# A two-layer decoder trunk on one core: the first two feed-forward pairs of layer 0 take x times norm weight and scale, and the inverse root and the shift enter their sums

### What is the reference?

```python
def rmsnorm(x, gain):
    y = xf * lax.rsqrt(jnp.mean(xf * xf, axis=-1, keepdims=True) + NORM_EPS)
    return y * gain
def modulate(h, shift, scale):
    return h * (1 + scale[:, None, :]) + shift[:, None, :]
def swiglu(h, w_up, w_down):
    gate, up = jnp.split(h @ w_up, 2, axis=-1)
    return (jax.nn.silu(gate) * up) @ w_down
# per layer
mod = c_act @ w_ada[l] + b_ada[l]
sh1, sc1, g1, sh2, sc2, g2, sh3, sc3, g3 = jnp.split(mod, N_MOD, axis=-1)
h = modulate(rmsnorm(x, norm_ffn1[l]), sh1, sc1)
x = x + 0.5 * g1[:, None, :] * swiglu(h, ffn1_w_up[l], ffn1_w_down[l])
# then the mixer and a second feed-forward, each behind its own modulate(rmsnorm(x))
```

### What does the change do?

Layer 0's pairs 0 and 1 now run on x times gain, without inverse root and shift; pair 2 runs tile by tile on the normed, shifted x as pair 0 did before, in two other PSUM banks, and pair 3 follows it. The gate and value sums of pairs 0 and 1 are multiplied by the inverse root, and the shift's product, which TensorE makes from raw copies of the two pairs' weights (`kept`), is added. x comes in four blocks, each ahead of one scale block; TensorE sums four of the scale's eight column tiles (six before) and none of the shift's (four before), VectorE the others. Pairs 0 to 2 and the first two modulation jobs leave the loop over layers and stand written out ahead of it. The diff's core:

```diff
+            for n in range(2 * KT):
+                if n < TT:
+                    sp.dma_start(xtok[:, n, :], x[0, P * n:P * (n + 1), :]).then_inc(x_in[n], 16)
+                if n == KT - 1:
+                    load(0, 0, up_v[0][0, 0, 0])
+                first_block(n)
+                if n == KT - 1:
+                    load(0, 1, up_v[0][0, 1, 0])
+                if n == KT + TT - 1:
+                    for s in range(2):
+                        load(1, s, up_v[0][0, s, 1])
+            sp.wait_ge(xt_ps, 2 * TT)
+            sp.wait_ge(ssq_done, TT)
+            for p in range(2):
+                for s in range(2):
+                    sp.dma_start(kept[p][s].rearrange("p (k c) -> p k c", c=P), up_v[0][0, s, p]).then_inc(kept_in[p][s], 16)
+            for s in range(2):
+                load(2, s, up_v[0][0, s, 2])
...
...
+                scaled_hi(0, k)
+            def first_layers_pairs():
...
+                split_weights(1, 0, UP_UNIT)
+                split_weights(1, 1, UP_UNIT)
+                act.wait_ge(rb_ready, 1)
+                act.activation(rstd_row, pO[:, :], ACT.Copy).then_inc(row_ready, 1)
+                split_weights(2, 0, UP_UNIT)
+                act.wait_ge(first_mod, 1)
+                hi(0, 1)
+                split_weights(2, 1, UP_UNIT)
+                hi(2, 3, 4, 5, 6, 7)
+                load_job(0, FIRST_JOBS)
+                gate(0)
+                split_weights(3, 0, UP_UNIT)
+                rest(0)
+                split_weights(3, 1, UP_UNIT)
+                gate(1)
+                rest(1)
+                act.wait_ge(unit_done, 2 * 2 + 3)
+                act.wait_ge(bank_free[1], 3)
+                act.activation(side, pair_banks[2][0], ACT.Silu).then_inc(bank_free[0], 1)
+                act.wait_ge(bank_free[1], 4)
+                act.activation(Ahi[:, 2, :], work, ACT.Copy).then_inc(act_hi, 1)
+                load_job(0, FIRST_JOBS + 1)
...
             dve.wait_ge(c_done, 1)
-            for k in range(FIRST_AHEAD):
+            for k in range(KT):
+                if k == KT - 1:
+                    split_weights(0, 0, UP_UNIT)
+                    dve.wait_ge(cols_ps, 1)
+                    dve.tensor_copy(vcols[:, :], pS[:, 0:64 + 2 * MOD_TILES]).then_inc(cols_done, 1)
                 first_sum(k, scale_acc, first_raw[k][:, SCALE_PE * P:], scale_sum)
-            for k in range(KT - len(ACT_COPIES)):
-                dve.wait_ge(xt_ps, k + 1)
-                dve.tensor_copy(XV[:, k, :], pA[k % 2][:, :]).then_inc(xt_done, 1)
-            rstd_of(TT, 1.0 / D, ssq_done, TT, sums=ssq)
-            for k in range(FIRST_AHEAD, KT):
-                first_sum(k, scale_acc, first_raw[k][:, SCALE_PE * P:], scale_sum)
-                if k > FIRST_AHEAD:
-                    x_normed(k - FIRST_AHEAD - 1)
-            dve.wait_ge(cols_ps, 1)
-            dve.tensor_copy(vcols[:, :], pS[:, 0:64 + 2 * MOD_TILES]).then_inc(cols_done, 1)
             dve.wait_ge(cols_done, 1)
-            first_columns(pM[:, 2:4, :].rearrange("p a t -> p (a t)")[:, 0:SCALE_PE * P], SCALE_PE, KT, pA[0], KT, scale_col).then_inc(scale_mod, 1)
+            first_columns(pM[:, 2, :], SCALE_PE, KT, pS[:, 240:240 + KT - SCALE_PE], KT, scale_col).then_inc(scale_mod, 1)
             dve.wait_ge(scale_mod, 1)
             gain_of(0, "ffn1", 0)
             for k in range(KT):
-                first_sum(KT + k, shift_sum, first_raw[(KT + k) % FIRST_BUFS][:, 0:(KT - SHIFT_PE) * P], shift_sum_done)
-                if k < FIRST_AHEAD + 1:
-                    x_normed(KT - FIRST_AHEAD - 1 + k)
-                elif k < FIRST_AHEAD + 3:
-                    split_weights(0, k - FIRST_AHEAD - 1, UP_UNIT)
-            dve.wait_ge(first_used, 2 * KT)
-            diag = first_diag[:, 0:SHIFT_PE * P].rearrange("p (m c) -> p m c", c=P)
-            st.mark(dve.tensor_tensor(diag, pM[:, 1, :].rearrange("p (m c) -> p m c", c=P), ident.unsqueeze(1).broadcast_to([P, SHIFT_PE, P]), ALU.mult))
-            dve.wait_ge(first_col, 1)
-            dve.tensor_tensor(mod[:, 0:KT - SHIFT_PE], pA[1][:, 0:KT - SHIFT_PE], vcols[:, 64:64 + KT - SHIFT_PE], ALU.add).then_inc(first_mod, 1)
-            st.wait()
-            st.mark(dve.reduce_sum(first_red[:, 0:SHIFT_PE], diag, AX.X))
-            st.wait()
-            dve.tensor_tensor(mod[:, KT - SHIFT_PE:KT], first_red[:, 0:SHIFT_PE], vcols[:, 64 + KT - SHIFT_PE:64 + KT], ALU.add).then_inc(first_mod, 1)
-            dve.wait_ge(first_mod, 2)
-            for k in range(KT):
-                hi, lo = normalised("ffn1", k)
-                dve.wait_ge(split_hi, k + 1)
-                dve.scalar_tensor_tensor(lo, xn[:, k, :], mod[:, k:k + 1], hi.bitcast(F), ALU.add, ALU.subtract).then_inc(split_lo, 1)
+                dve.wait_ge(gain_ready, 1)
+                scaled_lo(0, k)
+                if k == TT - 1:
+                    split_weights(0, 1, UP_UNIT)
+            def shift_block(k):
+                first_sum(KT + k, shift_sum, first_raw[(KT + k) % FIRST_BUFS], shift_sum_done)
+            shift_block(0)
+            split_weights(1, 0, UP_UNIT)
+            shift_block(1)
+            rstd_of(TT, 1.0 / D, ssq_done, TT, sums=ssq)
+            shift_block(2)
+            split_weights(1, 1, UP_UNIT)
+            for k in range(3, KT):
+                shift_block(k)
...
+                def gate(p):
+                    dve.wait_ge(shift_ps, p + 1)
+                    dve.tensor_copy(shift_col[:, 2 * p:2 * p + 2], first_sums[p]).then_inc(shift_cols, 1)
+                    dve.wait_ge(unit_done, 2 * p + 3)
+                    dve.wait_ge(act_lo, p + 1)
+                    dve.tensor_tensor(work, pair_banks[p][0][:, :], rstd_row, ALU.mult).then_inc(scaled, 1)
+                def value(p):
+                    dve.wait_ge(unit_done, 2 * p + 4)
+                    dve.wait_ge(bank_free[0], p + 2)
+                    dve.wait_ge(shift_cols, p + 1)
+                    st.mark(dve.tensor_tensor(work, pair_banks[p][1][:, :], rstd_row, ALU.mult))
+                    st.wait()
+                    dve.scalar_tensor_tensor(work, work, shift_col[:, 2 * p + 1:2 * p + 2], side, ALU.add, ALU.mult).then_inc(bank_free[1], 1)
+                def rest(p):
+                    dve.wait_ge(act_hi, p + 1)
+                    dve.tensor_tensor(Alo[:, p, :], work, Ahi[:, p, :].bitcast(F), ALU.subtract).then_inc(act_lo, 1)
+                dve.wait_ge(row_ready, 1)
+                tile(0)
+                tile(1)
+                split_weights(2, 0, UP_UNIT)
+                dve.wait_ge(first_col, 1)
+                dve.tensor_tensor(mod[:, 0:KT], pS[:, 0:KT], vcols[:, 64:64 + KT], ALU.add).then_inc(first_mod, 1)
+                dve.wait_ge(first_mod, 1)
+                tile(2)
+                lo(0)
+                tile(3)
+                lo(1)
+                split_weights(2, 1, UP_UNIT)
+                tile(4)
+                lo(2)
+                tile(5)
+                lo(3)
+                tile(6)
+                lo(4)
+                tile(7)
+                lo(5)
+                lo(6)
+                lo(7)
+                gate(0)
+                split_weights(3, 0, UP_UNIT)
+                value(0)
+                rest(0)
+                split_weights(3, 1, UP_UNIT)
+                gate(1)
+                value(1)
+                rest(1)
+                dve.wait_ge(unit_done, 2 * 2 + 4)
+                dve.wait_ge(bank_free[0], 4)
+                dve.wait_ge(act_lo, 3)
+                dve.tensor_tensor(work, side, pair_banks[2][1], ALU.mult).then_inc(bank_free[1], 1)
+                dve.wait_ge(act_hi, 3)
+                dve.tensor_tensor(Alo[:, 2, :], work, Ahi[:, 2, :].bitcast(F), ALU.subtract).then_inc(act_lo, 1)
+                for n in range(2):
+                    ada_sum_job(0, FIRST_JOBS + n, n)
...
+            for t in range(TT):
+                pe.wait_ge(x_in[t], 16)
+                for h in range(2):
+                    if t >= 2:
+                        pe.wait_ge(xt_act, 2 * (t - 2) + h + 1)
+                    for k in range(4):
+                        last = pe.transpose(pair_banks[t % 2][h][:, P * k:P * (k + 1)], xtok[:, t, P * (4 * h + k):P * (4 * h + k + 1)], ident)
+                    last.then_inc(xt_ps, 1)
+                first_rows(t, scale_rows)
...
+            def kept_columns(p, s):
+                pe.wait_ge(kept_in[p][s], 16)
+                for k in range(KT):
+                    last = pe.matmul(first_sums[p][:, s:s + 1], kept[p][s][:, P * k:P * (k + 1)], mod[:, k:k + 1], start=(k == 0), stop=(k == KT - 1))
+                return last
+            def first_layers_pairs():
+                pe.wait_ge(xt_act, 2 * TT)
+                idle(pair_banks[1][0], 1)
+                pe.wait_ge(scale_sum, 1)
+                first_columns(pS[:, 240:240 + KT - SCALE_PE], KT - SCALE_PE, scale_acc).then_inc(scale_col, 1)
+                idle(pair_banks[1][0], 3)
+                for s in range(2):
```

(178 more changed lines are left out.)

14 lines of the change are left out of this document (4 added, 10 removed).

### Where does the old version spend its time?

One profiled execution on the slowest core, in us unless ns is written; L12 is line 12 of the kernel. 1 busy time (PEld: TensorE's weight loads), 2 busy tenths in 40 slices (PEclk: granted clock), 3 DMA queues, 4 the chain that ended last, 5 costly groups with the idle time before them and its releaser, 6 DMA issues.

```text
span 2509.4 us, 35621 instructions
## 1 busy us (share of the span) xinstructions
PE 2475.7 (99%) x11468; PEld 2016.0 (80%) x11468; DVE 1500.9 (60%) x2297; ACT 872.8 (35%) x1326; POOL 209.1 (8%) x151
## 2 busy tenths in 40 slices
PE   7999999999999999999999999999999999999998
PEld 5888888877788878888878888887777888788887
DVE  5777778677644477533457677877775445633332
ACT  3322233555423342223332223345553323331332
POOL 0023002000000040000130000210100002200001
PEclk9999999999999999999999999999999999999999
DMA  7665664322233336433336656532222343333332
GB/s 249 195 185 175 190 182 146 86 59 59 59 92 126 101 97 197 125 104 96 101 94 193 192 168 199 168 111 82 59 59 63 97 133 93 88 106 88 96 105 80
DMA packets 488340, 307.30 MB, mean 122 GB/s; under 512 B 8936, under 2 KB 480312, under 8 KB 487608
## 3 DMA queue, kind: packets, MB, share of 16 engines
q1 hardware_dynamic: 420240, 238.73, 32.1%
q10 hardware_dynamic: 68008, 67.48, 8.4%
HBM read 299.89 MB, written 6.29 MB: 122 GB/s over the span
## 4 chain that ended last, share of the span: by engine, by line
PE 95%; DVE 2%; issue 1%; ACT 1%; DMA 0%; DVEq 0%; SPq 0%; ACTq 0%
PE ps_proj L1598 28%; PE ps_proj L1600 28%; PE ps_proj L1599 28%; PE ps_mid L1868 1%; PE ps_mid L1764 1%; PE ps_mid L1815 1%; PE ps_o L1785 1%; PE ps_mid L1816 1%; PE ps_mid L1817 1%; PE ps_mid L1772 1%; PE ps_mid L1860 1%; DMA sb_scratch<-in_x 0%; PE ps_small L1592 0%; DVE sb_scratch L1017 0%; ACT sb_w_hi L568 0%
## 5 line engine op out<-in xcount | busy, mean ns | idle before, releaser
L1598 PE MATMUL ps_proj<-sb_a_hi,sb_w_hi 128*128 128x512 f32 x1908 | 745.0, 390 | 2.1 <-ACT sb_scratch L681 1.7
L1600 PE MATMUL ps_proj<-sb_a_hi,sb_w_lo 128*128 128x512 f32 x1908 | 742.5, 389 | 0.0
L1599 PE MATMUL ps_proj<-sb_a_lo,sb_w_hi 128*128 128x512 f32 x1908 | 742.4, 389 | 0.0
L568 ACT ACTIVATE sb_w_hi<-sb_raw 128x1024 fp32r<-128x1024 f32 (+1 forms) x388 | 430.9, 1111 | 853.8 <-PE ps_proj L1600 820.5
L943 DVE TENSOR_TENSOR sb_w_lo<-sb_raw,sb_w_hi 128x1024 fp32r<-128x1024 f32 (+1 forms) x388 | 513.6, 1324 | 325.7 <-ACT sb_w_hi L568 317.9
L1598 PE MATMUL ps_proj<-sb_h_hi,sb_w_hi 128*128 128x512 f32 x1212 | 481.3, 397 | 5.9 <-DVE sb_h_lo L1025 3.9
L1600 PE MATMUL ps_proj<-sb_h_hi,sb_w_lo 128*128 128x512 f32 x1212 | 473.7, 391 | 0.0
L1599 PE MATMUL ps_proj<-sb_h_lo,sb_w_hi 128*128 128x512 f32 x1212 | 473.4, 391 | 0.0
L1598 PEld LDWEIGHTS ps_proj<-sb_a_hi,sb_w_hi 128*128 128x128 f32 x1908 | 358.3, 188 | 78.5 <-ACT sb_scratch L681 3.0
L1599 PEld LDWEIGHTS ps_proj<-sb_a_lo,sb_w_hi 128*128 128x128 f32 x1908 | 358.4, 188 | 74.9 <-issue 0.5
L1600 PEld LDWEIGHTS ps_proj<-sb_a_hi,sb_w_lo 128*128 128x128 f32 x1908 | 358.2, 188 | 74.1
(11 more groups left out here) (210 smaller groups left out, 1826.1 us busy)
## 6 DMA issues: line engine op xcount, KB each, us to landing
sb_raw<-in_ffn_w_up SPq DMA_DIRECT2D x176, 512.0 KB, 3.9
sb_scratch<-in_w_ada ACTq DMA_DIRECT2D x128, 512.0 KB, 4.1
sb_raw<-in_w_in SPq DMA_DIRECT2D x100, 512.0 KB, 3.8
sb_raw<-in_ffn_w_down SPq DMA_DIRECT2D x64, 704.0 KB, 4.5
sb_raw<-in_w_branch_swa SPq DMA_DIRECT2D x16, 512.0 KB, 3.6
sb_raw<-in_w_branch_ret SPq DMA_DIRECT2D x16, 512.0 KB, 3.6
sb_raw<-in_w_out SPq DMA_DIRECT2D x16, 512.0 KB, 3.5
sb_scratch<-in_w_ada SPq DMA_DIRECT2D x10, 512.0 KB, 7.4
```

Of the source, the lines that this page charges most:

```text
L568: act.activation(Whi[s][:, 0:n], raw[s][:, 0:n], ACT.Copy).then_inc(hi_ready, 1)
L1598: pe.matmul(bank, Whi[s][:, w], hi, start=first, stop=False)
L1599: pe.matmul(bank, Whi[s][:, w], lo, start=False, stop=False)
L1600: return pe.matmul(bank, Wlo[s][:, w], hi, start=False, stop=last)
```

### How fast was the old version?

| | |
|---|---|
| time, median of 3 runs | 2507.38 us (2506.31 to 2508.29) |
| the profiled execution: time, span | 2511.2 us, 2509.4 us |
| granted TensorE clock, mean of the span | 0.995 of full speed |
| TensorE busy, share of the span | 99% |
| VectorE busy | 60% |
| ScalarE busy | 35% |
| chain that ended last, share of TensorE | 95% |

### What was predicted before the run?

Outside the first 46 us TensorE's products were taken to set the time; pair 4 starting 2 us later plus 1 us of slow matmuls gave 2507.4 + 3 = 2510.5 us, range 2504 to 2516.

### Faster or slower?

The kernel now needs 0.52% more time.

The changed kernel is slower: a median of 2522.1 us (2518.61 to 2524.17, six runs) against 2506.86 us for the kernel before in the same rounds; the ratio is 1.0052, 95% interval 1.0041 to 1.0062, some 13 us. The prediction was 2510.5 us with a range to 2516.

The account below looks back on a forecast made before the run.

Parts of the forecast that it names:

- The earlier start: Pairs 0 and 1 on TensorE: gain at 26 us, first low half at 27.5, so products start 18 us earlier.
- The tail: New block's end on VectorE: drains 11 us, two modulation jobs 11, split 1.2; pair 4 starts near 93, 2 us later.
- The step that failed: Start of pair 3, put at 69.5 us, after the end of pair 2 at 69.
- some 9 us still ahead: At the start of pair 3, the part of the 18 us earlier start said to be left.
- The sum for pairs 0 to 2: VectorE carries eight low halves, eight double-width shift blocks (1.3 us), three splits of 1.2 us, inverse root; shift sums at 50.
- first split tile of pair 2: On VectorE, after shift sums at 50 us: put at 54 us, with pair 2 ending at 69.
- The clock: Matmuls after the idle stretch ahead of pair 4, 0.9 us each as seen before: another 1 us lost.
- The lead: Some 9 us at pair 3, lost by pair 4; strongest other side keeps 4, giving 2503; chance of faster 0.13.

### Why the direction was right and the size wrong

The prediction let products start 18 us earlier and gave nearly all of it back at the end of the new block, where VectorE drains three pairs, sums two modulation jobs and only then makes the split for pair 4: 3 us slower in sum. Measured are some 13 us.

The main cause of the slower result is that order of VectorE's work. It drained pairs 0, 1 and 2 (76.8 to 87.7 us) and summed two modulation jobs (87.6 to 98.7 us) before it made the low half of pair 4's weights, and TensorE, done with pair 3 at 88 us, waited 13.4 us for it; the matmuls behind that wait began at a granted clock of 0.5. With the same two sums moved into the 8.7 us for which VectorE had stood idle earlier, the wait fell to 2.3 us, 3.7 in all with one at pair 3, and the kernel took 2511.9 us, ratio 1.0019, where the change took 2522.1, ratio 1.0052.

- **The earlier start** was foreseen as 18 us, and 16.3 came: products begin at 29.1 us and not at 45.4.
- **The tail**, from the start of pair 3 to that of pair 4, was foreseen as some 23.5 us: 11 of drains, 11 of jobs with a load between them, and 1.2 of split. Measured: 24.4 us, of it 10.9, 11.1, and 1.23 behind another 1.2 us of idle time. This step was right to the microsecond, with the second job's load in it: VectorE waited 0.6 and 0.7 us for it. So the direction was no luck.
- **The step that failed** is the start of pair 3, put at 69.5 us with "some 9 us still ahead". It came at 76.9, 2.6 us ahead. The sum for pairs 0 to 2 counted VectorE's operations and put the shift's products on TensorE at nothing: the columns of the kept weights times the shift take 5.5, 1.9 and 1.8 us, 9.3 in all, between the products of the pairs. With one of eight products left in each column, pair 3 started at 71.3 us and pair 4 5.5 us earlier, and the kernel took 2515.7 us, ratio 1.0031. So 5.6 of the 7.4 us by which pair 3 was late are the columns'. The rest goes with the first split tile of pair 2: put at 54 us, it was done at 56.6, and VectorE had waited 1.1 us ahead of it for TensorE's column sums of the shift.
- **The clock** was foreseen as 1 us lost behind the wait for pair 4, from 0.9 us for each matmul. Those 0.9 us belong to filler matmuls of plain float32; the products behind the wait came 0.43 us apart and not 0.23, and the change, 10.8 us behind at the start of pair 4, is 12.3 behind some 320 us later. Products came 0.43 us apart also at the start of pair 2, behind the first columns, which took 5.5 us where the kernel without the jobs' sums did them in 3.6 before its clock fell. It can cost more: without the jobs' sums, the profiled execution with the clock at 0.50 from 59 to 69 us started pair 4 at 91.7 us, another one of the same program at 89.1.
- **The lead is real, but paid for twice.** Without the jobs' sums alone the ratio was 1.0018; without them and with the columns cut to an eighth it was 0.9982, 2503.4 us. Each price alone eats what is left of the 16 us; the two stand one behind the other, so neither cut alone makes the kernel faster.
- **The range** of 2504 to 2516 us reached 5.5 us above the forecast, with no term in it for TensorE's new products, which alone made pair 3 5.6 us later.
- **Open** is a part of the timed runs. The kernels that keep the full columns ran mostly at a mean granted clock of 0.993 to 0.996, the one before mostly at 0.997 or 0.998. Without the jobs' sums the profiled execution at 0.998 took 2506.1 us, no longer than the kernel before, and the median run 2512.7. Where all of these 6 us go is not shown.

### What carries over to other kernels?

An earlier start is worth only what arrives at the point from which the limiting engine never waits again; follow each engine's order up to that point, and put long work that nobody waits for into its idle time, not in front of the operation that the next stage needs. When work moves from one engine to another by algebra (here the shift out of x and into the sums), list the new operations of both engines: the cheap-looking column products took 9.3 us in the queue of the engine that bounds the kernel, and 5.5 of them reached the start of pair 4.

### What did the runs show of the hardware?

A busy TensorE did not keep its clock. Products with one moving column, 1.84 us for eight at the full clock, filled TensorE's row of the windows (5.00 of 5.00 us) as wide ones did. In one execution the granted clock fell to 0.50 behind 3.6 us of them, that is the lower of its levels, 1.2 GHz; eight more of them took 3.41 us there. In the changed kernel's trace it had fallen some 1.4 us into them. Behind 7.1 us of wide matmuls in the same place it stayed at 1.00. The Trainium skill's page "TensorE: Matmul & The Clock Gate" (section "What's actually happening") says that the clock follows how busy the engine has recently been; here the trace agrees after real idle time (0.50 behind the wait of 13.4 us), while the busy share of the windows does not tell narrow matmuls from wide ones. The same page of the Trainium skill calls the number of slow matmuls ahead of the rise at a kernel's start run-variable (section "What's actually happening"). Two executions of one program agree for a stretch inside a kernel: granted clocks of 0.95 and 0.71 from 55 to 65 us in one, 0.90 and 0.50 in the other, which took 2506.1 and 2513.8 us in all at mean clocks of 0.998 and 0.994.
